# A transformer-style layer on eight cores: bf16 copies of MLP weights in DRAM, a parted second slab, a prepared last sum and a new order of work

**Trace summary.** The page is one execution under the profiler, slowest core; times in us unless marked ns, Lnnn a source line. Parts: engine busy times, 40 slices in busy tenths (PEclk is TensorE's granted clock), DMA queues, the critical chain, the costliest instruction groups (busy, mean ns, idle before and its releaser), DMA issues.

```text
span 1076.9 us, 23795 instructions; the slowest of 8 cores (1056.9 to 1076.9 us)
## 1 busy us (share of the span) xinstructions
PE 1004.7 (93%) x7824; PEld 588.5 (55%) x7824; DVE 543.9 (51%) x1313; ACT 600.5 (56%) x1490; POOL 91.5 (8%) x128
## 2 busy tenths in 40 slices
PE   3799989997999999898899999999999999999996
PEld 2344654443445776444344677544444667664685
DVE  3266675663654333767446432564646554384303
ACT  3254376984445457698345436699856755443201
POOL 3000100010100000001001000000110010010000
PEclk9899999999999999999999999999999999999998
DMA  9975888499769585729999587671999777999911
GB/s 151 194 157 79 129 124 165 125 152 198 114 91 171 97 150 113 227 102 139 175 146 146 101 129 123 150 238 17 163 159 212 119 183 181 142 161 192 182 39 79
DMA packets 90389, 153.90 MB, mean 143 GB/s; under 512 B 7712, under 2 KB 75040, under 8 KB 84000
## 3 DMA queue, kind: packets, MB, share of 16 engines
q0 software_dynamic: 77888, 116.42, 67.8%
q1 hardware_dynamic: 11952, 35.66, 10.3%
q10 hardware_dynamic: 432, 0.32, 0.1%
HBM read 243.63 MB, written 12.58 MB: 238 GB/s over the span
## 4 chain that ended last, share of the span: by engine, by line
PE 73%; DMA 11%; ACT 7%; issue 4%; DVE 4%; SPq 1%; POOL 0%; ACTq 0%; DVEq 0%; POOLq 0%
PE bank L710 48%; PE bank L916 18%; PE bank L841 4%; ACT pt L1023 4%; DMA arena<-x 3%; DMA xres<-x 2%; DMA wsl<-w_in 2%; DMA arena<-w_mo 1%; PE bank L720 1%; DMA arena<-w_mqT 1%; DMA gbc<-g_mix_post 1%; PE bank L892 1%; PE bank L853 1%; ACT arena L964 1%; ACT junk L1095 0%
## 5 line engine op out<-in xcount | busy, mean ns | idle before, releaser
L710 PE MATMUL bank<-actT,wsl 128*128 128x512 bf16 x1312 | 303.6, 386 | 10.5 <-DMA wsl<-w_in 4.7
L710 PE MATMUL bank<-wsl,actT 128*128 128x512 bf16 x960 | 222.8, 379 | 4.7 <-DVE arena L1396 2.1
L710 PEld LDWEIGHTS bank<-actT,wsl 128*128 128x128 bf16 x1312 | 125.7, 99 | 160.4 <-issue 25.7
L916 PE MATMUL bank<-wsl,arena 128*128 128x256 bf16 x1792 | 206.8, 273 | 0.1
L916 PEld LDWEIGHTS bank<-wsl,arena 128*128 128x128 bf16 x1792 | 171.4, 98 | 27.7 <-issue 6.2
L1023 ACT ACTIVATE pt<-bank,biasI 128x512 bf16<-128x512 f32 (+3 forms) x288 | 159.4, 642 | 27.0 <-PE bank L710 16.5
L710 PEld LDWEIGHTS bank<-wsl,actT 128*128 128x128 bf16 x960 | 89.4, 98 | 108.4 <-issue 12.7
L1082 ACT ACTIVATE f32p<-bank 128x512 f32<-128x512 f32 x128 | 75.9, 600 | 104.5 <-PE bank L710 96.0
L1437 DVE TENSOR_TENSOR arena<-f32p 128x512 bf16<-128x512 f32 x128 | 87.0, 690 | 92.9 <-ACT f32p L1082 92.2
L1023 ACT ACTIVATE pt<-bank,small 128x128 bf16<-128x128 f32 (+3 forms) x192 | 85.6, 530 | 51.4 <-PE bank L841 30.8
L1525 POOL DMA_DIRECT2D wsl<-w_ff x57 | 40.8, 715 | 428.4 <-PE bank L710 305.4
(11 more groups left out here) (172 smaller groups left out, 1049.8 us busy)
## 6 DMA issues: line engine op xcount, KB each, us to landing
wsl<-w_ff POOLq DMA_DIRECT2D x57, 1024.0 KB, 12.8
wsl<-w_in POOLq DMA_DIRECT2D x14, 1024.0 KB, 13.4
wsl<-w_out POOLq DMA_DIRECT2D x8, 1024.0 KB, 9.6
xres<-x SPq DMA_DIRECT2D x12, 512.0 KB, 7.9
arena<-x SPq DMA_DIRECT2D x12, 512.0 KB, 11.6
out<-xres SPq DMA_DIRECT2D x12, 512.0 KB, 5.7
wsl<-folded_k POOLq DMA_DIRECT2D x5, 1024.0 KB, 7.3
wsl<-folded_v POOLq DMA_DIRECT2D x5, 1024.0 KB, 6.8
```

The costliest lines, as they stand in the source:

```text
L710: inst = eng.matmul(out, lhsT=l, rhs=r, start=(first and i == 0), stop=(last and i == len(pairs) - 1))
L916: inst = eng.matmul(b[:, c0:c0 + 256], lhsT=arena[:, kg * 16 + i, t * 128:(t + 1) * 128], rhs=wt[:, i, :], start=(opens and i == 0), stop= ...
```

**Starting point.**

| | before |
|---|---|
| time, median of 3 runs (lowest, highest) | 1079.76 us (1078.73, 1082.28) |
| the profiled execution: its time | 1078.46 us |
| the profiled execution: span of the slowest core (core 1) | 1076.9 us |
| spans of cores 0 to 7 | 1062.3, 1076.9, 1058.6, 1075.4, 1056.9, 1076.3, 1068.3, 1062.6 us |
| mean granted TensorE clock of cores 0 to 7 | 0.994, 0.987, 0.994, 0.988, 0.995, 0.987, 0.991, 0.993 |
| busy on core 1: PE, DVE, ACT, POOL | 1004.7, 543.9, 600.5, 91.5 us |
| HBM read, written | 243.63 MB, 12.58 MB |

**Computes.**

```python
h = rmsnorm(x, g_mix_pre)
proj = h @ w_in                      # fq fk fv f_logit cq ck cv
y_fox = forgetting_attention(fq, fk, fv, f_logit)      # causal, 8 heads of 64
y_chk = chunked_relpos_attention(cq, ck, cv, rel_bias) # own chunk + 8 before
y = concat(rmsnorm(y_fox, g_fox_out), rmsnorm(y_chk, g_chk_out))
x = x + rmsnorm(y @ w_out, g_mix_post)
h = rmsnorm(x, g_mem_pre)
y = memory_cross_attention(h, rmsnorm(mem, g_mem_kv), w_mq, w_mk, w_mv, w_mo)
x = x + rmsnorm(y, g_mem_post)
h = rmsnorm(x, g_ff_pre)
y = square(relu(h @ w_ff1)) @ w_ff2  # 1024 -> 4096 -> 1024
x = x + rmsnorm(y, g_ff_post)
```

**Patch.**

- The MLP slabs get bf16 copies in DRAM (`copy_f1`, `copy_f2`, 8 slabs each). Block 0 and block 1 still load from float32; in block 1 ScalarE issues a store of each slab, and a buffer that held such a slab is loaded again only after its store has landed. Blocks 2 and 3 load from the copies, and each load waits for its copy's store.
- The second slab (`fk` of block 0) is loaded in four parts with a semaphore each, as the first one was.
- The load of `cf32` goes from ScalarE's queue to SyncE's, behind the first four x tiles; the gate weights go behind the four parts of the first slab.
- The gains come from a tensor that holds them 128 times over, a row for each partition, instead of one row read for all partitions.
- In the last block the sum over the first three quarters, with the epsilon term, is prepared after quarter 2, and the logarithm takes the last quarter by its scale and the rest by its bias; VectorE's reduction after the last quarter falls away.
- The last tile of the result is stored in two halves.
- ORDER is another string throughout. Of its eight rows the first three are shown.

```diff
--- before.py
+++ after.py
@@ -19,6 +19,10 @@
 VW = 66
 EX = NW + 3
 DIRECT = [(kind, 0, h) for kind in ("q", "mo") for h in range(2)]
+LATE_GATE = True
+FIRST = ("in", 0, "fq")
+PARTED = (FIRST, ("in", 0, "fk"))
+LAST = (NSB - 1, 3)
 FF_EPS = (18, 21, 24, 27)
 GBC_PARTS = ((0, 512), (512, 768), (768, 1024))

@@ -31,14 +35,14 @@
 GROUPS = [("fq", 0), ("fk", 512), ("fv", 1024), ("cq", 1544), ("ck", 2056), ("cv", 2568)]

 
-ORDER = ("xzPxzxztttzxtpgxpczipxppzptpxpppptzSpSpxzVnpSVpStpptxpVgpnSVjjSjSVzVjQnjSQzpjVxjVeSjPnPQjjjyjtjQSjtjVkVyjSnlklklkYjkkSkkcYVljSnVllmjiSmnVmSV"
-         "jSmVnSymVmVllmYmoyooboSZYXmmommbomZTmmXomTVqwwbqwqZwwodXwwwqwTdSwbwwwwZwVXqqwdDSTDDVnSoooSVbobSVqZXQZSVnqdSVooTSVTbVZDSXQoVSnobVSTZSVQTXzSVf"
-         "xxffffztxfffffSVzffnfftVxfyQftXfzfftfffKppfySffpYfVfKSKKYVffSfSVpnSVKKSfVKKSVKSnVfSVFFgFSVFFVSFSVnFSVFFSVFFSVFFKKKFVSFncFVFFiySFFVyYFSFFVSFK"
...
+ORDER = ("xxPxzxztztzttppgpxcxzppixzpxttzzptSptSgjppjjpVjjpSjVjjpppjjpjnxQpVQSpjxzSjVnjSjVztSVpnQtVSPjVlepnQkPljkkykkykkYSllYVSknmVSjjVSnmSVjmcSVSlnli"
+         "SVnlSVVlmymVSmYmyomobZooVmTmmmYmbXmmooqmwbwwZXwZodqSoTSVXwbqVSQwZwnqwTDwwwwwdwXTwwqDqdSoVooDbqZVoSbXdZqSVoToVnbSXQDSVZToSVoSVbSZnVQTSVTSVffz"
+         "xfxfSfVnfVfffSfXyfVftffxfzzfffSzfxtftyfQtVfXfSgKVfYfKKpfffSKnffSVpKVpSpYVSffSFFVFFFVFKKKFSFKFnSFVFFFVSFKVSFSVnFFVSFSVFSnVFcViyFSFySFVFKVSYFV"
...

 
 def host_consts():
@@ -297,6 +301,21 @@
 def early(key):

     return key in DIRECT or key[0] in ("k", "v", "mqT", "mo1") or key[:2] in (("in", 0), ("out", 0))
+
+
+COPIED = {("f1", k): 1 for k in range(8)}
+COPIED.update({("f2", q, kg): 1 for q in range(4) for kg in range(2)})
+
+
+def copy_of(key):
+
+    group = (key[0],) + key[2:]
+    return group if group in COPIED and key[1] >= COPIED[group] else None
+
+
+def copied(key):
+
+    return copy_of(key) is not None and key[1] == COPIED[copy_of(key)]

 
 def tables(seq):
@@ -439,9 +458,15 @@
                 signal("dv_fg", lab)
                 if q == 3:
                     holds("ff", 2, ("f2",) + lab, ("dv_fo", (I, t)))
+                if q == 2 and I == NSB - 1:
+                    for x in g:
+                        signal("dv_fa", (I, x))
         elif k == "fo":
-            signal("dv_fa", u[1:])
+            if u[1] < NSB - 1:
+                signal("dv_fa", u[1:])
             signal("ac_fr", u[1:])
+            if u[1:] == LAST:
+                signal("dv_fh", u[1:])
             signal("dv_fo", u[1:])

     loads, owner = [], {}
@@ -452,7 +477,7 @@
     for key in slabs:
         here, b, end, cnt = min(x for x in free if x[1] != EX or early(key))
         free.remove((here, b, end, cnt))
-        cnt += key not in DIRECT
+        cnt += key not in DIRECT and key not in PARTED
         slab_at[key] = (b, cnt)
         slab_before[key] = (end, owner.get(b))
         owner[b] = key
@@ -495,20 +520,20 @@
     w_in_d = din("w_in", [D, D_IN])
     relt_d = din("rel_layout", [128, 8, 256])
     w_out_d = din("w_out", [D, D])
-    g_mix_post_d = din("g_mix_post", [D])
     w_mqT_d = din("w_mqT", [D, D])
     w_mk_d = din("w_mk", [D, D])
     w_mv_d = din("w_mv", [D, D])
     w_mo_d = din("w_mo", [D, D])
-    g_mem_post_d = din("g_mem_post", [D])
     w_ff1_d = din("w_ff1", [D, 4 * D])
     w_ff2_d = din("w_ff2", [8, 128, 4096])
-    g_ff_post_d = din("g_ff_post", [D])
     columns_d = din("columns", [128, 56])
+    rows_d = din("rows", [3, 128, D])
+    g_mix_post_d, g_mem_post_d, g_ff_post_d = [rows_d[i] for i in range(3)]
     w_gate_d = din("w_gate", [1, 128, 64])
     w_cq_d = din("w_cq", [4, 128, 1024])
     consts_d = din("consts", [128, 576])
     folded_d = {"q": nc.dram_tensor("folded_k", [2, 128, 4096], BF16).ap(), "mo": nc.dram_tensor("folded_v", [2, 128, 4096], BF16).ap()}
+    copy_d = {"f1": nc.dram_tensor("copy_f1", [8, 128, 4096], BF16).ap(), "f2": nc.dram_tensor("copy_f2", [8, 128, 4096], BF16).ap()}
     out_d = nc.dram_tensor("out", [S_TOK, D], F32, kind="ExternalOutput").ap()

     es = ExitStack()
@@ -620,22 +645,27 @@
     dv_own = es.enter_context(nc.semaphore("dv_own"))
     d = {k: es.enter_context(nc.semaphore("d_" + k)) for k in
          ["cbf", "wfg", "cf", "small", "gbc0", "gbc1", "gbc2", "wcq",
-          "RT", "xf0", "xf1", "xf2", "xf3", "mem0", "mem1", "xs0", "xs1", "xt2", "xt3", "xr0", "xr1", "xr2", "xr3", "st0", "st1", "st2", "st3",
-          "w0", "w1", "w2", "w3", "w4", "w5", "w6", "w7", "w8", "fold0", "fold1", "fold2", "fold3", "gbc_last"] + [f"fq{c}" for c in range(4)]}
+          "RT", "xf0", "xf1", "xf2", "xf3", "mem0", "mem1", "xs0", "xs1", "xt2", "xt3", "xr0", "xr1", "xr2", "xr3", "st0", "st1", "st2", "st3", "st_half",
+          "w0", "w1", "w2", "w3", "w4", "w5", "w6", "w7", "w8", "fold0", "fold1", "fold2", "fold3", "gbc_last"] + [f"{name}{c}" for name in ("fq", "fk") for c in range(4)] + ["copy_" + "_".join(str(x) for x in group) for group in COPIED]}

     def bank_of(label):
         return bank[T["bank"][label]]

-    def bcast_row(ap1d, c0, c1):
-        return bass.AP(tensor=ap1d.tensor, offset=c0, ap=[[0, 128], [1, c1 - c0]])
-
     def wview(w):
         return w.rearrange("(kc p) n -> p kc n", p=128)

     w_in_v = wview(w_in_d)

+    def copy_row(group):
+        return copy_d[group[0]][group[1] if group[0] == "f1" else 2 * group[1] + group[2]].rearrange("p (k n) -> p k n", n=512)
+
+    def copy_stored(group):
+        return d["copy_" + "_".join(str(x) for x in group)], 16
+
     def slab_src(key):
         kind = key[0]
+        if copy_of(key) is not None and not copied(key):
+            return copy_row(copy_of(key))
         if kind == "in":
             c0 = dict(GROUPS)[key[2]]
             return w_in_v[:, :, c0:c0 + 512]
@@ -684,11 +714,9 @@
     def slab_buf(key):
         return wsl[slab_at[key][0]]

-    FIRST = ("in", 0, "fq")
-
     def slab_sem(key):
         b, uses = slab_at[key]
-        return d[f"w{b}"], 16 * (uses - (b == slab_at[FIRST][0]))
+        return d[f"w{b}"], 16 * uses

     def k_ready(I, kind, m):
         name = "fk" if kind == "fox" else "ck"
@@ -787,8 +815,8 @@
                 mm(b[:, :], [(wcq[:, k, :], hT[I][:, k, :]) for k in range(8)]).then_inc(s["pe_pj"], 1)
                 return
             wt = slab_buf(slab_of(I, name))
-            if slab_of(I, name) == FIRST:
-                pe.wait_ge(d[f"fq{c}"], 16)
+            if slab_of(I, name) in PARTED:
+                pe.wait_ge(d[f"{name}{c}"], 16)
             else:
                 pe.wait_ge(*slab_sem(slab_of(I, name)))
             pe.wait_ge(s["dv_tr"], n["dv_tr", ("mix", I, 3)])
@@ -1080,9 +1108,18 @@
             rl = f32p[take_tmp(act, u)]
             act.wait_ge(s["pe_f1"], n["pe_f1", u[1:]])
             eng.activation(out=rl[:], in_=bank_of(u)[:, :], func=AF.Relu).then_inc(s["ac_rl"], 1)
+            if u[2] % 4 == 0:
+                store_copy(("f1", u[1], u[2] // 4))
+
+        def store_copy(key):
+            if copied(key):
+                act.wait_ge(*slab_sem(key))
+                eng.dma_start(out=copy_row(copy_of(key)), in_=slab_buf(key)).then_inc(copy_stored(copy_of(key))[0], 16)

         def f2(u):
             _, I, q, kg, t = u
+            if t == 1:
+                store_copy(("f2", I, q, kg))
             g = f2_group(I, q, t)
             if kg == 0 or t != g[-1]:
                 return
@@ -1101,13 +1138,16 @@
             _, I, t = u
             act.wait_ge(s["dv_fa"], n["dv_fa", u[1:]])
             act.wait_ge(s["dv_fe"], n["dv_fe", (I, t)])
-            chain(eng.activation(out=ff_col(t, 5), in_=ff_col(t, 4), func=AF.Ln, bias=fe_col(I, t), scale=1.0 / D))
+            if I == NSB - 1:
+                act.wait_ge(s["ac_fs"], n["ac_fs", (I, 3, f2_group(I, 3, t)[0])])
+                chain(eng.activation(out=ff_col(t, 5), in_=ff_col(t, 3), func=AF.Ln, bias=ff_col(t, 4), scale=1.0 / D))
+            else:
+                chain(eng.activation(out=ff_col(t, 5), in_=ff_col(t, 4), func=AF.Ln, bias=fe_col(I, t), scale=1.0 / D))
             settle()
             eng.activation(out=ff_col(t, 6), in_=ff_col(t, 5), func=AF.Exp, scale=-0.5).then_inc(s["ac_fr"], 1)

         eng.dma_start(out=cbf[:].bitcast(F32), in_=consts_d[:, 256:576]).then_inc(d["cbf"], 16)
         eng.dma_start(out=small[:], in_=columns_d).then_inc(d["small"], 16)
-        eng.dma_start(out=cf32[:], in_=consts_d[:, 0:256]).then_inc(d["cf"], 16)
         act.wait_ge(s_carry, 1)
         chain(eng.activation(out=junk[:, 0:8], in_=carry[:, 0, :], func=AF.Square))
         settle()
@@ -1173,6 +1213,8 @@
             eng.wait_ge(s[end[0]], n[end])
         if before in DIRECT:
             eng.wait_ge(*spilled(before))
+        elif before is not None and copied(before):
+            eng.wait_ge(*copy_stored(copy_of(before)))

     def last_item(J, kind, m, until=None):
         items = [x for x in attn_items(J, kind) if until is None or x[1] <= until]
@@ -1471,6 +1513,14 @@
             eng.tensor_tensor(out=dst, in0=bank_of(lab)[:, 0:256 * len(g)].rearrange("p (t n) -> p t n", n=256),
```

(63 more changed lines are left out.)

**Estimate beforehand.** TensorE was taken to bound the kernel, busy 1004.7 of 1076.9 us; gains of 3 + 3 + 1 - 1 + 2, so 8 us, plus tenths from the last store, take 1079.8 to about 1071.5 us, range 1060 to 1084 us.

**Effect.** The kernel now needs 0.63% more time.

| | before | after |
|---|---|---|
| time, median | 1080.19 us | 1087.53 us |
| ratio after / before, 95% interval | | 1.0063 (1.0045 to 1.0080) |
| profiled execution: time, span of the slowest core | 1078.46, 1076.9 us | 1085.27, 1083.7 us |
| spans of all cores, lowest to highest | 1056.9 to 1076.9 us | 1070.4 to 1083.7 us |
| HBM read, written | 243.63, 12.58 MB | 210.07, 29.36 MB |

The changed kernel is slower by 0.6%. It reads 33.6 MB less and writes 16.8 MB more. In a few executions, of either kernel, one half of the chip ran slower as a whole; the ratios leave these out, while the medians contain them.

The account below looks back on a forecast made before the run.

Parts of the forecast that it names:

- the sixteen added stores of block 1 hold buffers longer and take back about 1 us: Block 1: writing the bf16 copies keeps slab buffers occupied longer, a loss of about 1 us.
- The copies' gain: Blocks 2 and 3: copies halve what the slabs read, but PE rarely waits for a slab by then.
- The stall on an x load at 700 us: On the chain at 700 us: this load of 10.01 us may shorten, worth 1 us.
- The parted second slab: Start: four parts and small loads moved out of the x tiles' way give back about 3 of 4.7 us waited.
- The new order: Around 236 to 263 us: more MLP units ahead of the transposes shorten x-load stalls of 13.13 and 10.41 us, worth 3 us.
- The end: Last four tiles: without the reduction and its two handovers 2 us less; the store in halves gives some tenths.
- The strongest counter-case: Copy stores crowd block 1's x and slab loads, and the new order stalls, each 10.01 us; near 1085 us, slower 0.20.

**Why the prediction was wrong.**

**The outcome.** The prediction forecast 1071.5 us, faster by 8 us, in a range of 1060 to 1084 us. The kernel took 1087.53 us against 1080.19 us, 0.6% slower. The main cause is the bytes of the sixteen stores that write the bf16 copies in block 1. With the copies left out the same kernel took 1067.69 us (0.9856 of before); with the stores kept and nothing read from the copies it took 1090.34 us (1.0083). With stores of a sixteenth of the bytes, and all their instructions and waits in place, it was at 0.9905.

**The step that failed: "the sixteen added stores of block 1 hold buffers longer and take back about 1 us".** They took back about 20 us (1087.53 less 1067.69; by the ratios, 1.0063 less 0.9856, it is 2.1% or 22 us). The place and the direction were named, but the size was not worked out, though the profile before showed how little room there was. Between 480 and 690 us its DMA engines were busy for 0.82 of the time; that leaves 38 us of room (0.18 x 210 us). In the changed kernel the stores' queue took 21.3% of the 16 engines' time in that stretch, which is 45 us. So they couldn't fit in without pushing something back. In the first 120 us of it, where the first matrix's eight stores start, the share before was 0.91 already, 11 us of room for 22 us of stores. The measured share went to 1.00 and PE's busy time in the stretch from 200.8 to 183.0 us. Such a sum says that the stores don't fit, and not what they cost: it has 7 us too much for the stretch and 11 us too much for its first 120 us, and the kernel lost 20 us.

**It is the bytes more than the hold.** The prediction spoke of buffers held longer, and the waits of the trace seem to confirm it: between 480 and 690 us GpSimd waited 118.7 us in all for copies to land. Where the same bytes were written from a resident tile, so that no buffer waited for them, the kernel was still at 1.0051 (1.0021 to 1.0080, from two executions), against 1.0083 (1.0055 to 1.0112) with the real stores. The hold can add at most the small rest, and the runs don't tell that rest from nothing. A wait that names the store as its releaser shows who came last; it doesn't show what the loss would be without that wait.

**Room matters, not only the number of stores, but it isn't all.** Copies of the first matrix alone, whose stores fall where the engines were at 0.94 in the kernel without copies, cost 1.5 points over no copies. Those of the second matrix alone, where the share was 0.65, cost 0.7 points, though their 22 us would have had room there (0.35 x 90, so 31 us). Which loads a store delays must count as well, and no run tells this apart from the room. In the changed kernel the load of a slab of the input projection was pushed back most: 28.73 us on the chain of waits, and a 10.5 us wait of PE, the longest one for a slab. The Trainium skill, in DMA: Bandwidth & Descriptors, section Issuing engines are not separate DMA queues, says that transfers from any engine end up on the same 16 DMA engines and interleave. The trace agrees: the stores were ScalarE's and the loads GpSimd's, and the median landing of the `w_in` slabs went from 11.4 us without the copies to 21.0 us with them.

**The clock added to it.** PE stood from 553.2 to 563.7 us for want of that slab. The granted clock, 1.00 from 520 to 550 us, was 0.77 in the ten microseconds from 550 us and 0.54 in the next ten, and back at 1.00 from 570 us; without the copies it was 1.00 in all three. Over 480 to 690 us it was 0.93 in the changed kernel and 0.98 without copies. As the clock has two levels, 1.2 and 2.4 GHz, 0.93 means that about a seventh of the stretch was spent at the lower one. The two effects together come to the loss: on the mean of the eight cores PE was busy for 186.7 us at a clock of 0.951, against 201.2 us at 0.981 without copies. As an estimate, busy time times clock, that is 177.6 against 197.4 us, so 19.8 us of work at full speed are missing.

**The copies' gain: rightly called small.** The prediction said that in blocks 2 and 3 PE rarely waits for a slab. The DMA share from 690 to 1050 us fell from 0.82 to 0.48 and PE was busy for 351.7 of the 360 us, against 354.2 us before and 352.3 us without copies. The stall on an x load at 700 us, for which it counted 1 us, did vanish from the chain. But it is also gone in the kernel without copies, and with the order of before it is still there (8.15 us), so the 1 us was put down to the wrong part.

**The parted second slab: 3 us forecast, none found.** The 4.7 us wait went away at the second slab, as foreseen. In the kernel without copies and with the order of before it came back at the third: 4.54 us there, and its matmuls began at 49.23 us instead of 48.11 us. On the mean of the eight cores PE was busy for 35.2 us of the first 60, against 37.7 us before, so the start became a little worse. The loads at the start share the DMA engines, at a share above 1 between 20 and 60 us, so the first wait was probably a symptom of the sum of bytes; the parted slab and the moved small loads were not tested apart.

**The new order: 3 us forecast, about 11 us found.** It takes the ratio from 0.9954 to 0.9856, which is 1.0% of 1080 us. On the mean of the eight cores 5.7 us more of PE's work lie in the first 100 us, 2.0 us between 240 and 300 us and 1.5 us between 300 and 480 us. The prediction had looked for the gain at the x loads around 250 us alone, where one of the two did leave the chain. Its reason, more MLP units ahead of the transposes, was not tested, and the gain isn't assigned to single waits.

**The end: 2 us and some tenths forecast, 3.4 us found.** The last matmul is now 6.3 us from the end of the span, before it was 9.7 us. The kernel without copies and with the order of before shows the same 6.3 us, and gained 0.5% in all. The prepared sum and the store in halves were not taken apart.

**The strongest counter-case** named 1085 us, from two losses of about 10 us each: stores crowding the loads of block 1, and a new order that stalls. The first was the right mechanism and cost twice that; the second did not happen, as the order gained about 11 us. That its time came close is luck. The weight of 0.20 was too low for the first half of it, which was set beside the gains and never checked against the room on the DMA engines.

**What to carry to other kernels.**

Before adding transfers to a stretch, set their DMA time beside the room in that very stretch (one less the share, times its length), not beside the whole span's. If they don't fit, expect a loss, and measure it, as the sum doesn't size it. Bytes that are saved later pay back nothing if PE was not waiting for them there; here 33.6 MB less of reads bought nothing measurable and 16.8 MB of writes cost 1.8 to 2.3%. When a change is a bundle, split it along the parts that share no resource: here a gain of 1.4% was hidden behind a loss of 2.1%. And when a wait for one part of a load goes away, look at the next load before booking it.

**What the runs showed of the hardware.**

- The sixteen stores of 1 MB in bf16 (16.97 MB with the rest of their queue) took 4.1% of the 16 DMA engines' time over the span from the slab buffers (2592 packets), 4.4% from a tile in 4 KB rows read twice (4640 packets) and 5.3% from 1 KB rows read eight times (16928 packets). As copies from DRAM to DRAM they took 5.9% (800 packets), and this was the dearest by far: 1128.29 us for the kernel, ratio 1.048. Long packets don't make a DRAM-to-DRAM copy cheap.
- The share doesn't hold that whole price. 5.9% of 1126 us is 66 us, 21 us more than for the stores from SBUF, but the ratio rose by 4.0 points over theirs (1.0480 against 1.0083), which is 43 us. What else such a copy takes, in DRAM or elsewhere, stays open.
- Slabs loaded from the bf16 copies landed in 5.4 us at the median, those from float32 in 14.0 us in the same kernel (12.7 us in the kernel without copies, where no store is beside them). The software queue's share was 57.3% with the copies in use and 69.4% with the stores alone. The saving on the DMA engines is real; this kernel had no use for it where it fell.
